# The last quarter of a feed-forward block contracted token tile by token tile, with the final norm fused per tile

### What does this kernel compute?

```python
    for l in range(DEPTH):
        h = rms_norm(x, attn_norm_g[l])
        proj = h @ w_in[l]
...
        merged = gates[:, :, 0] * p_a + gates[:, :, 1] * p_b + gates[:, :, 2] * p_m
        x = x + merged @ w_out[l]
        hf = rms_norm(x, ffn_norm_g[l])
        x = x + jnp.square(jax.nn.relu(hf @ w_ff1[l])) @ w_ff2[l]
    return rms_norm(x, final_norm_g)
```

### What was edited?

In the last quarter TensorE contracts strips 0 to 3 as before, and then strips 4 to 7 all with tile 0 and after that all with tile 1. The final norm goes tile by tile: the squares are scaled by 1/32 before they are summed, so that their sum is the mean; the half-0 means of both tiles get epsilon early; tile 0 has its mean, its power, its two pieces and their stores before tile 1's last addition. Gain and scale are one instruction for pieces 0, 1 and 3. Piece 2 is multiplied by the gain on VectorE ahead of time, scaled on ScalarE and stored from ScalarE's queue; SyncE stores pieces 0, 1 and 3.

```diff
@@ sync
+            for j in (0, 1, 3):
+                sp.wait_ge(sig["y_ready"], min(j, 2) + 1)
+                sp.dma_start(yT[:, 512 * j:512 * (j + 1)], y_part(j)).then_inc(y_stored[j], 16)
@@ tensor, ff2: the loop body of before is now part(m, t)
+                together = 4 if q == QUARTERS - 1 else KC
+                for m in range(together):
                     for t in range(NT):
...
+                        part(m, t)
+                for t in range(NT):
+                    for m in range(together, KC):
+                        part(m, t)
@@ scalar
-                                   accum_out=st[:, c:c + 1]).then_inc(sig["x2_sum"], 1)
+                                   scale=1.0 / 32, accum_out=st[:, c:c + 1]).then_inc(sig["x2_sum"], 1)
...
             square_x2(1)
+            act.wait_ge(sig["x2g_ready"], 1)
+            act.wait_ge(sig["y_rstd"], 2)
+            act.activation(y_part(2), y_part(2), ACT.Copy, scale=st[:, ST_Y_RSTD + 1:ST_Y_RSTD + 2]).then_inc(sig["y_scaled"], 1)
+            act.wait_ge(sig["y_scaled"], 1)
+            act.dma_start(yT[:, 2 * 512:3 * 512], y_part(2)).then_inc(y_stored[2], 16)
@@ vector
-            x2_of(1)
...
+            def mean_of(t):
+                c = ST_Y_MS + t
+                dve.wait_ge(sig["x2_ms"], 1)
+                dve.wait_ge(sig["x2_sum"], NT + t + 1)
+                dve.tensor_tensor(st[:, c:c + 1], st[:, c:c + 1], sums[:, t, 1:2], ALU.add).then_inc(sig["x2_sums"], 1)
+
+            def y_of(j):
+                c = ST_Y_RSTD + j // 2
+                dve.wait_ge(sig["y_rstd"], j // 2 + 1)
+                dve.scalar_tensor_tensor(y_part(j), y_part(j), st[:, c:c + 1], gain_row[:, 512 * (j % 2):512 * (j % 2 + 1)],
+                                         ALU.mult, ALU.mult).then_inc(sig["y_ready"], 1)
+
+            dve.wait_ge(sig["x2_sum"], NT)
+            dve.tensor_scalar(st[:, ST_Y_MS:ST_Y_MS + NT], sums[:, :, 0], EPS, None, ALU.add).then_inc(sig["x2_ms"], 1)
             dve.wait_ge(gain_loaded, 16)
...
+            dve.tensor_tensor(y_part(2), y_part(2), gain_row[:, 0:512], ALU.mult).then_inc(sig["x2g_ready"], 1)
+            x2_of(1, 0)
+            mean_of(0)
+            for j in range(2):
+                y_of(j)
+            x2_of(1, 1)
+            mean_of(1)
+            y_of(3)
@@ gpsimd
-            power(st[:, ST_Y_RSTD:ST_Y_RSTD + NT], st[:, ST_Y_MS:ST_Y_MS + NT], NT, sig["y_rstd"])
+            for t in range(NT):
+                pool.wait_ge(sig["x2_sums"], t + 1)
+                power(st[:, ST_Y_RSTD + t:ST_Y_RSTD + t + 1], st[:, ST_Y_MS + t:ST_Y_MS + t + 1], 1, sig["y_rstd"])
```

More of the change, by code:

```diff
@@ L163, in build @@
             x1_ready hf_hi hf_ready x1_turned x1_copied x1_sum x1_ms r2_ready
-            ff1_evicted hid_hi hid_sq hid_ready first_done x2_ready x2_sum x2_sums x2g_ready
+            ff1_evicted hid_hi hid_sq hid_ready first_done x2_ready x2_sum x2_sums x2g_ready y_scaled
             x2_ms y_rstd y_ready""".split()
@@ L179, in dve_evictions @@
             return s - V_S + 1 - (MEM0 - QM_S if s >= MEM0 else 0)
+        y_part = lambda j: x2[:, j // 2, 512 * (j % 2):512 * (j % 2 + 1)]
         program = ctx.enter_context(nc.Block())
@@ L499, in ff2, with part @@
                     pe.wait_ge(sig["x1_copied"], 4)
-                for m in range(KC):
+                def part(m, t):
                     s, half, pair = ff2_strip(q, m), m // 4, m % 4
@@ L503, in ff2 @@
                     pe.wait_ge(sig["w_lo"], s - HALVED + 1)
-                    for t in range(NT):
[L505 to L516, removed]
+                    for i in range(2):
+                        k = 2 * pair + i
+                        if half == 0 and t == 0:
+                            pe.wait_ge(sig["hid_ready"], q * KC + k + 1)
+                        tokens, cols = slice(k * T + t * P, k * T + (t + 1) * P), slice(512 * i, 512 * (i + 1))
+                        begin, end = q == 0 and k == 0, q == QUARTERS - 1 and k == KC - 1
+                        pe.matmul(acc(half, t), hi[:, tokens], wh[:, cols], start=begin, stop=False)
+                        pe.matmul(acc(half, t), hi[:, tokens], wl[:, cols], start=False, stop=False)
+                        last = pe.matmul(acc(half, t), lo[:, tokens], wh[:, cols], start=False, stop=end)
+                    if t == 0 and q == QUARTERS - 1 and pair == 3:
+                        last.then_inc(sig["first_done"], 1)
+                    if t == 1:
+                        last.then_inc(sig["strip_done"], 1)
+                together = 4 if q == QUARTERS - 1 else KC
+                for m in range(together):
+                    for t in range(NT):
+                        part(m, t)
+                for t in range(NT):
+                    for m in range(together, KC):
+                        part(m, t)
             for q in range(QUARTERS):
@@ L1103, in ff1, with x2_of @@
                     split_lo(ff1_strip(q, j) + LO_AHEAD)
[L1105 to L1114, removed]
+            def x2_of(half, t):
+                cols = slice(512 * half, 512 * (half + 1))
+                if t == 0:
+                    dve.wait_ge(sig["first_done"], half + 1)
+                else:
+                    dve.wait_ge(sig["strip_done"], ff2_strip(QUARTERS - 1, 4 * half + 3) + 1)
+                dve.scalar_tensor_tensor(x2[:, t, cols], acc(half, t), st[:, ST_R2 + t:ST_R2 + t + 1], x1_tok[:, t, cols],
+                                         ALU.mult, ALU.add).then_inc(sig["x2_ready"], 1)
             for q in range(QUARTERS):
@@ L1127, in _ @@
                         dve.wait_ge(sig["r2_ready"], 1)
-                        x2_of(0)
-            x2_of(1)
-            dve.wait_ge(gain_loaded, 16)
[L1132 to L1149, removed]
+                        for t in range(NT):
+                            x2_of(0, t)
@@ new lines, in _ @@
+            sums = st[:, ST_Y_SUM:ST_Y_SUM + 2 * NT].rearrange("p (t j) -> p t j", j=2)
+            def mean_of(t):
[8 more added lines that the diff above has]
+                                         ALU.mult, ALU.mult).then_inc(sig["y_ready"], 1)
@@ L1186, in _ @@
                 pool.tensor_tensor(t3[:, 0:T], t3[:, 0:T], t3[:, 2 * T:3 * T], ALU.add).then_inc(sig["merged_sum"], 1)
-            pool.wait_ge(sig["x2_ms"], 1)
-            power(st[:, ST_Y_RSTD:ST_Y_RSTD + NT], st[:, ST_Y_MS:ST_Y_MS + NT], NT, sig["y_rstd"])
+            for t in range(NT):
+                pool.wait_ge(sig["x2_sums"], t + 1)
+                power(st[:, ST_Y_RSTD + t:ST_Y_RSTD + t + 1], st[:, ST_Y_MS + t:ST_Y_MS + t + 1], 1, sig["y_rstd"])
 def layout(x, mem, positions, attn_norm_g, w_in, swa_sinks, sgu_ln_g, sgu_ln_b, sgu_w_s, sgu_b_s, mem_norm_g,
```

### What did one profiled run look like?

One profiled execution on the slowest core, in us unless ns is written; L12 is line 12 of the kernel. 1 busy time (PEld: TensorE's weight loads), 2 busy tenths in 40 slices (PEclk: granted clock), 3 DMA queues, 4 the chain that ended last, 5 costly groups with the idle time before them and its releaser, 6 DMA issues.

```text
span 386.6 us, 6651 instructions; the slowest of 8 cores (384.6 to 386.6 us)
## 1 busy us (share of the span) xinstructions
PE 371.0 (96%) x2691; PEld 348.4 (90%) x2691; DVE 256.5 (66%) x365; ACT 208.4 (54%) x353; POOL 25.9 (7%) x38
## 2 busy tenths in 40 slices
PE   7989999999999999998999999999999999999990
PEld 6989999999899999998999988998889988999870
DVE  2778999878777656999756754477436765377534
ACT  3785944866468544435445943564436643465420
POOL 0041100002000003561000000000000000000000
PEclk9999999999999999999999999999999999999996
DMA  7999565355354545356756577355864577455303
GB/s 206 307 296 298 189 204 167 110 163 158 115 164 151 157 143 192 124 170 180 243 172 210 158 229 204 126 196 182 241 195 127 199 213 213 129 193 184 108 1 109
DMA packets 18926, 68.88 MB, mean 178 GB/s; under 512 B 2192, under 2 KB 2320, under 8 KB 18896
## 3 DMA queue, kind: packets, MB, share of 16 engines
q1 hardware_dynamic: 18576, 67.77, 56.1%
q0 software_dynamic: 320, 0.69, 0.6%
HBM read 66.72 MB, written 1.05 MB: 175 GB/s over the span
## 4 chain that ended last, share of the span: by engine, by line
issue 55%; PE 35%; DVE 3%; DMA 2%; POOL 2%; ACT 0%; POOLq 0%; DVEq 0%; SPq 0%
PE PS L224 9%; PE PS L225 8%; PE PS L226 8%; DMA XW<-xw 2%; PE PS L267 1%; POOL z_raw L1186 1%; PE PS L261 1%; PE PS L263 1%; PE PS L262 1%; DVE z_raw L1064 1%; POOL z_raw L1184 1%; PE PS L292 1%; DVE M_lo L1070 1%; PE PS L293 1%; PE PS L294 1%
## 5 line engine op out<-in xcount | busy, mean ns | idle before, releaser
L765 DVE TENSOR_TENSOR W_lo<-RAW,W_hi 128x1024 fp32r<-128x1024 f32 x116 | 145.0, 1253 | 33.5 <-ACT W_hi L530 33.1
L530 ACT ACTIVATE W_hi<-RAW 128x1024 fp32r<-128x1024 f32 x116 | 122.2, 1054 | 82.6 <-PE PS L513 42.9
L224 PE MATMUL PS<-H_hi,W_hi 128*128 128x256 f32 (+1 forms) x496 | 142.8, 288 | 0.0
L225 PE MATMUL PS<-H_lo,W_hi 128*128 128x256 f32 (+1 forms) x496 | 141.3, 285 | 0.0
L226 PE MATMUL PS<-H_hi,W_lo 128*128 128x256 f32 (+1 forms) x496 | 141.2, 285 | 0.0
L224 PEld LDWEIGHTS PS<-H_hi,W_hi 128*128 128x128 f32 x496 | 95.6, 193 | 2.9 <-issue 2.3
L225 PEld LDWEIGHTS PS<-H_lo,W_hi 128*128 128x128 f32 x496 | 95.7, 193 | 0.1
L226 PEld LDWEIGHTS PS<-H_hi,W_lo 128*128 128x128 f32 x496 | 95.7, 193 | 0.0
L1099 DVE TENSOR_TENSOR XW<-XW 128x256 f32<-128x256 f32 x32 | 13.6, 425 | 35.9 <-ACT XW L732 35.9
L732 ACT ACTIVATE XW<-PS 128x256 f32<-128x256 f32 x32 | 12.3, 383 | 35.8 <-PE PS L226 35.5
L511 PE MATMUL PS<-W_hi,M_hi 128*128 128x512 f32 x64 | 24.9, 389 | 0.0
(11 more groups left out here) (173 smaller groups left out, 545.1 us busy)
## 6 DMA issues: line engine op xcount, KB each, us to landing
RAW<-weights SPq DMA_DIRECT2D x116, 512.0 KB, 4.1
XW<-xw SPq DMA_DIRECT2D x3, 832.0 KB, 11.6
mem_x<-memT SPq DMA_DIRECT2D x2, 512.0 KB, 13.6
yT<-G SPq DMA_DIRECT2D x4, 256.0 KB, 3.5
XW<-xw SPq DMA_DIRECT2D x1, 864.0 KB, 6.3
C<-small SPq DMA_DIRECT2D x1, 640.0 KB, 9.6
XW<-XW POOLq DMA_DIRECT2D x4, 128.0 KB, 7.8
mem_x<-gfin SPq DMA_DIRECT2D x1, 512.0 KB, 5.9
```

The lines of the kernel that those rows point to most:

```text
L224: pe.matmul(out, wh, hi, start=start, stop=False, skip_group_check=shared)
L225: pe.matmul(out, wh, lo, start=False, stop=False, skip_group_check=shared)
L530: act.activation(W_hi[s % W_SLOTS][:], RAW[s % RAW_SLOTS][:], ACT.Copy).then_inc(sig["w_hi"], 1)
L765: dve.tensor_tensor(lo[:], raw, f32(hi[:]), ALU.subtract).then_inc(sig["w_lo"], 1)
```

### How long did it take before?

| | |
|---|---|
| median of 3 runs | 388.67 us (388.19 to 388.72) |
| the profiled execution's own time | 388.47 us |
| its span | 386.6 us (eight cores: 384.6 to 386.6) |
| TensorE busy with products | 371.0 us, 96% |
| VectorE busy | 256.5 us, 66% |
| ScalarE busy | 208.4 us, 54% |
| GpSimd busy | 25.9 us, 7% |
| DMA | 68.88 MB, mean 178 GB/s |

### Faster or slower?

Run time went down by 0.98%.

The changed kernel took 384.70 us (median of 4 runs, 384.31 to 385.01) against 388.43 us of the kernel before (4 runs, 388.02 to 388.72): 3.7 us faster, ratio 0.9902, 95% interval 0.9882 to 0.9923. The profiled execution took 384.31 us; its span is 382.5 us on the slowest core (380.7 to 382.5).

The account below looks back on a forecast made before the run. TensorE sets the pace up to the last product, then a chain of single pieces sets the end. Last piece 2.5 us earlier, stores 3.3 to 4.2 us: span ends at 383.1 to 384.0 us, time 385.7 us, range 384.9 to 386.4.

Parts of the forecast that it names:

- TensorE ends at the same time, without stalls: Last quarter's products: same products reordered, tile 0 complete at about 371.1 us, no stall expected, same end of TensorE.
- tile 0's norm and stores: Before TensorE's end: sum of squares, power, products and both stores, about 8 us, almost wholly under tile 1's 5.4 us of products.
- The chain to the last piece: Behind tile 1's last product: addition, squares, one sum, power, last pieces; ends near 379.8 us instead of 382.34, 2.5 us earlier.
- The stores: From last piece to span's end: two stores on two queues replace four on one; 3.3 to 4.2 us remain of 4.26.
- The way to be slower: Store from ScalarE's queue lands at GpSimd's 7.8 us; span ends near 388.2 us, time 390.3 us; chance of slower 0.03.

### Why was the prediction right in its mechanism and too small in its size?

**The main cause.** What stands behind the last product was cut from two tiles' norm and stores to one tile's. From the start of tile 1's addition to the end of the span it took 10.23 us before and 6.76 us after, in the mean of the cores: 3.47 us less, and the mean span of the cores over all runs fell by 3.49 us. It takes both halves of the change: with the new order of the products alone the mean span moved 0.05 us, with the new norm and the old order it fell by 2.32 us, and with both by 3.49 us. Of the new norm only the fusing of gain and scale was tried alone (1.16 us); the shares of the rest were not taken apart.

**TensorE ends at the same time, without stalls: right.** The prediction expected the same end of TensorE and tile 0 complete four steps of 1.36 us before tile 1. Tile 0's addition started 5.44 us before tile 1's, four times 1.36 us, and TensorE was busy without a gap from 360 to 375 us. In the two profiled executions tile 1's addition started 0.75 us apart in the mean of the cores. Most of that is scatter: on three cores of the kernel before the granted clock was at 1.2 GHz for a part of the first 32 us, and without these three 0.25 us are left. The new order alone left the mean span at 385.41 us against 385.46. One reading of the prediction does not add up: it put tile 0's norm and stores at about 8 us and had them lie almost wholly under 5.4 us of products. They took about 6.6 us (369.98 to some 376.6 us, with the landing of the second store) and outlasted the products by about 1.2 us, which cost nothing, since tile 1's first store is issued at 378.6 us.

**The chain to the last piece: right.** The prediction put the end of the last piece (of the four 512-column pieces of the output, the one scaled last) 2.5 us earlier; it was 2.58 us (5.79 to 3.21 us after the addition's start).

**The stores: the step that failed.** The prediction said that of the 4.26 us from the last piece to the end of the span 3.3 to 4.2 us should remain, since two stores on two queues replace four on one, and it built its time on about 0.5 us less. Measured over the cores the stretch went from 4.44 to 3.55 us, 0.89 us less: the term had the right direction and was mis-sized. The prediction took the kernel before from its slowest core alone (4.26 us, where the eight cores range from 3.79 to 5.19 us; on the slowest cores of the two profiled executions it went from 4.26 to 3.88 us), and it counted stores and queues, where the runs show that the stretch depends on how closely the stores follow each other at the end. With the gain fused into the scaling and nothing else changed, four stores from one queue followed each other every 0.66 us instead of every 0.44 us, and the stretch was 3.61 us. With tile 0's two stores held back behind tile 1's last piece, all computation in place, it grew from 3.55 to 5.47 us, one store's landing rose to 4.8 us, and the kernel took 386.82 us instead of 384.70.

The Trainium skill, page "DMA: Bandwidth & Descriptors", section "Issuing engines are not separate DMA queues", says that transfers started by different engines run on the same 16 DMA engines and that a second issuer saves only issuing time. The runs agree: with all four stores from SyncE the mean span was 382.10 us against 381.97, a difference within the scatter of runs. ScalarE's store took 2.7 to 3.3 us to land, where SyncE's beside it took 2.2 to 2.8 us.

**The sum.** The prediction of 385.7 us missed 384.70 us by 1.0 us. It forecast a gain of 3.0 us on 388.67 us; the mean span gave 3.49 us (0.5 us of the miss: 0.4 us in the stores, 0.1 us in the chain). The kernel before measured 388.43 us beside the changed one (0.24 us). The median of the slowest core fell by 3.73 us against 3.49 us of the mean core (0.24 us), which with 4 runs of each is within the scatter of which cores lose clock at the beginning: the interval of the ratio alone is 0.9882 to 0.9923, or 3.0 to 4.6 us. So about half of the 1.0 us is the mis-sized stretch of the stores, and the other half is scatter of the two medians. The measured time lies 0.2 us below the forecast's range of 384.9 to 386.4 us; a gain of 3.73 us on the 388.67 us that the forecast started from would have been inside it.

**The way to be slower did not come.** The prediction named one way: a store of ScalarE's queue that lands as late as GpSimd's transfers (7.8 us) would have ended the span at 388.2 us (from a piece done at 379.8 us it would be 387.6 us; the rest is not accounted for). It landed after 2.7 to 3.3 us.

### What carries over to other kernels?

Give the last tile of a kernel as little as possible behind the last product: reorder the last accumulation so that the other tiles are complete while TensorE still works, and split the epilogue per tile, since either half alone brought 0.05 and 2.32 us where both brought 3.49 us. Count the stores in it: the time from the last piece to the end of the span is not a constant. It was 3.55 us with half of the bytes out early, 3.61 us with four stores spread over the last pieces, 4.44 us with four close together, and 5.47 us with all four behind the last piece. To tell a change of the end from the scatter of the beginning, measure from the start of the last addition to the end of the span on all cores, compare spans averaged over cores and runs, and look at the granted clock of each core's beginning.

### What did the runs show of the hardware?

- Landings depend on the neighbours. A 256 KB store of SyncE landed 2.2 to 2.8 us after its issue with one store of ScalarE beside it or one of its own 0.6 us apart, 2.3 to 3.6 us in the kernel where all stores, in two pairs, came from SyncE, and after up to 4.8 us as one of four held back to the end. SyncE's issue of a store took 0.33 to 0.35 us in the first case, 0.43 us at most in the second and up to 0.86 us in the third.
- GpSimd's power on one column took 0.55 us while VectorE was idle and 0.99 us, on every core, when it started beside VectorE's fused product of 0.74 us, both inputs of which lie in SBUF. The Trainium skill, page "SBUF — State Buffer", section "SBUF: two separate sides", says that a VectorE operation with two SBUF inputs and a GpSimd operation that reads SBUF exclude each other for a whole instruction. The trace agrees that one held up the other, but not to the full extent: GpSimd started 0.16 us behind VectorE's product and ended 0.41 us after its end, where a power that had to run wholly after it would have needed 0.55 us.
- Four fused products started 0.66 us apart and four scalings 0.40 us: what fusion saves in one pass it pays back in part when the fused pass stands behind the power, 2.74 us against 1.67 us.
